# A mixture of experts with split products, tokens stationary, the second layer one tile behind, and weights loaded where the expert changes

**Profiler page.** How to read it: one execution, slowest core, us unless ns; L and a number is a source line. 1 busy time by engine, 2 the same in 40 slices (tenths; PEclk the granted TensorE clock), 3 DMA queues, 4 the chain that set the end, 5 groups by cost and what they waited for, 6 DMA issues and landing times. The chain is left out here.

```text
span 2316.3 us, 56847 instructions
## 1 busy us (share of the span) xinstructions
PE 2015.3 (87%) x24353; PEld 1729.3 (75%) x24353; DVE 991.6 (43%) x2237; ACT 687.4 (30%) x1626; POOL 441.6 (19%) x557
## 2 busy tenths in 40 slices
PE   5999999987839993998989989779898499999986
PEld 2888888857726772998879979768787488888862
DVE  3565555245773325555546545453543300000006
ACT  4101111245645533433424424220222011111113
POOL 0000000007420004444435522113000000000003
PEclk9999999998868985999989989879998699999998
DMA  6233333204114325111111100035321599999967
GB/s 256 91 110 107 118 118 118 100 22 173 65 50 169 138 96 153 47 36 58 36 46 42 41 15 4 19 115 191 121 85 57 197 354 356 354 356 356 358 231 272
DMA packets 114182, 326.00 MB, mean 141 GB/s; under 512 B 18768, under 2 KB 65456, under 8 KB 102704
## 3 DMA queue, kind: packets, MB, share of 16 engines
q1 hardware_dynamic: 81488, 245.83, 29.9%
q0 software_dynamic: 10800, 41.95, 5.0%
q10 hardware_dynamic: 21680, 35.13, 4.4%
HBM read 256.43 MB, written 66.44 MB: 139 GB/s over the span
## 5 line engine op out<-in xcount | busy, mean ns | idle before, releaser
L2778 PEld LDWEIGHTS f_pab<-f_xt,f_w 128*128 128x128 f32 x2240 | 257.2, 193 | 17.4 <-issue 17.4
L2778 PE MATMUL f_pab<-f_xt,f_w 128*128 128x128 f32 x2240 | 257.5, 276 | 0.8 <-ACT f_xt L2808 0.8
L340 PE MATMUL b_ps<-b_h_hi,b_w_lo 128*128 128x512 f32 (+1 forms) x672 | 239.7, 357 | 8.5 <-DVE b_h_lo L414 8.4
L340 PE MATMUL b_ps<-b_h_lo,b_w_hi 128*128 128x512 f32 (+1 forms) x672 | 238.9, 355 | 0.0
L340 PE MATMUL b_ps<-b_h_hi,b_w_hi 128*128 128x512 f32 (+1 forms) x672 | 238.4, 355 | 0.0
L340 PEld LDWEIGHTS b_ps<-b_h_hi,b_w_lo 128*128 128x128 f32 x672 | 128.0, 190 | 26.4 <-issue 8.6
L2034 DVE TENSOR_TENSOR q_zz<-d_two_i,q_pn 128x128 f32<-128x128 f32 x400 | 100.4, 284 | 108.3 <-PE q_pn L1887 107.2
L340 PEld LDWEIGHTS b_ps<-b_h_hi,b_w_hi 128*128 128x128 f32 x672 | 127.9, 190 | 17.7
L340 PEld LDWEIGHTS b_ps<-b_h_lo,b_w_hi 128*128 128x128 f32 x672 | 128.1, 191 | 17.3
L2793 PE MATMUL f_po<-f_w,f_act 128*128 128x512 f32 x280 | 129.0, 603 | 3.8 <-issue 1.0
L2832 DVE TENSOR_TENSOR f_act<-f_act,f_pab 128x256 f32<-128x256 f32 x35 | 14.8, 421 | 256.7 <-ACT f_act L2813 256.7
(11 more groups left out here) (483 smaller groups left out, 4642.5 us busy)
## 6 DMA issues: line engine op xcount, KB each, us to landing
f_w<-in_w SPq DMA_DIRECT2D x35, 2048.0 KB, 9.8
f_w<-in_w SPq DMA_DIRECT2D x35, 1024.0 KB, 10.0
ys_scratch<-f_out ACTq DMA_DIRECT2D x35, 512.0 KB, 9.0
b_wmod<-in_w_mod ACTq DMA_DIRECT2D x16, 1024.0 KB, 7.0
w_first<-in_w_in SPq DMA_DIRECT2D x14, 1024.0 KB, 4.8
sig_scratch<-b_stage POOLq DMA_DIRECT2D x20, 640.0 KB, 3.6
c_bc<-row_scratch SPq DMA_DIRECT2D x20, 512.0 KB, 4.0
su_scratch<-d_stage SPq DMA_DIRECT2D x16, 640.0 KB, 3.0
```

Of the source, the lines that this page charges most:

```text
L340: mm = pe.matmul(ps[j % 2][:, n, 0:width], rounded(wt[:, j // 2, k, (j % 2) * P:(j % 2 + 1) * P]), rounded(ht[:, k, first:first + width]), ...
L2778: mm = pe.matmul(pab[:, b, w, f * P:(f + 1) * P], w13[:, b, w, k, f * P:(f + 1) * P], xt[:, b, k], start=(k == 0), stop=(k == KD - 1))
```

**Timings so far.**

| what | value |
|---|---|
| median of 3 runs | 2314.49 us (2310.81 to 2320.63) |
| the profiled execution: time, span | 2318.17 us, 2316.3 us |
| mean granted TensorE clock | 0.922 |
| busy share of PE, DVE, ACT, POOL | 87%, 43%, 30%, 19% |
| DMA over the span | 326.00 MB, mean 141 GB/s |
| first weight load of the experts issued | 1824.10 us from the start |
| last store of the experts issued | 2252.5 us from the start |

**Reference program.**

```python
D_MODEL, N_EXPERTS, D_EXPERT = 1024, 16, 256
expert_id = g_sel[:, None] * EXPERTS_PER_GROUP + top_i
combine = jnp.sum(jax.nn.one_hot(expert_id, N_EXPERTS) * top_w[..., None], axis=1)
a = jnp.einsum('nd,edf->nef', t, p['moe_w1'])
b = jnp.einsum('nd,edf->nef', t, p['moe_w3'])
act = jax.nn.silu(a) * b * combine[..., None]
return jnp.einsum('nef,efd->nd', act, p['moe_w2'])
```

**Change tried.** The experts' products are computed in split form: x, h, w13 and w2 each as hi and lo, three fp32r products for one. The tokens are stationary and 512 columns of weights move. ScalarE makes the hi parts, VectorE the lo parts of w13, x and h, and GpSimd those of w2, anew for every tile. The hidden rows h are now transposed on TensorE too. TensorE's order in turn q is the first layer of tile q, the transposes of h of q-1 and of x of q+1, and the second layer of q-1. The raw weights have one buffer (in `c.y`, free by then), loaded in two halves of w13 and one w2, only where `fresh` says that the tile's expert differs from that of the tile before; the split w13 lies in a ring of six quarter slots, the split w2 in two buffers. The order of w13 in DRAM follows the new halves, the loops are unrolled, and `gate2`, `fgain` and a scratch tile move to other places.

```diff
@@ phase_e_route
+            do(dve.memset(differs[:, 0:1], 1.0))
+            do(dve.tensor_tensor(differs[:, 1:SLOT_TILES], owner[0:1, 1:SLOT_TILES], owner[0:1, 0:SLOT_TILES - 1], ALU.not_equal))
+            do(dve.tensor_copy(c.fresh[:, :], differs[:, :]))
@@ phase_f_experts
-    RING = 2
-        w13 = sb("f_w13", [P, RING, 2, KD, DEXP])
-        w2 = sb("f_w2", [P, RING, 2, D])
...
+    PARTS, SLOTS = 4, 6
+        w13 = flat[:, 0:4 * D].rearrange("p (c n) -> p c n", c=PARTS)
+        w2 = flat[:, 4 * D:6 * D].rearrange("p (f n) -> p f n", f=2)
+        w13_hi, w13_lo = sb("f_w13_hi", [P, SLOTS, 2, 512]), sb("f_w13_lo", [P, SLOTS, 2, 512])
+        w2_hi, w2_lo = sb("f_w2_hi", [P, 2, 2, D]), sb("f_w2_lo", [P, 2, 2, D])
+        xt_hi, xt_lo = sb("f_xt_hi", [P, 2, 4, P]), sb("f_xt_lo", [P, 2, 4, P])
+        ht_hi, ht_lo = sb("f_ht_hi", [P, 2, P]), sb("f_ht_lo", [P, 2, P])
...
+                fresh = sp.value_load(c.fresh[0:1, q:q + 1], min_val=0, max_val=1)
+                for half in range(2):
+                    wait_reuse(sp, w13_split, max(0, PARTS * (q - 1) + 2 * half + 2))
+                    sp.dma_start(w13[:, 2 * half:2 * half + 2].rearrange("p c n -> p (c n)"),
+                                 io["w13"][bass.ds(e, 1), half].rearrange("o p n -> p (o n)"), cond=fresh).then_inc(w13_in[half], 16)
+                wait_reuse(sp, w2_split, 2 * q)
+                sp.dma_start(w2[:, :, :].rearrange("p f n -> p (f n)"),
+                             io["w2"][bass.ds(e, 1)].rearrange("o p k n -> p (o k n)"), cond=fresh).then_inc(w2_in, 16)
...
+            def low_w2(q):
+                for f in range(2):
+                    pool.wait_ge(w2_hi_set, 2 * q + f + 1)
+                    pool.tensor_tensor(rounded(w2_lo[:, q % 2, f]), w2[:, f], w2_hi[:, q % 2, f], ALU.subtract).then_inc(w2_split, 1)
...
+                if 2 <= q + 1 <= LAST:
+                    gather(q + 1)
+                low_w2(q)
...
+            def first(q):
+                wait_reuse(pe, prod_set, max(0, q - 1))
+                for part in range(PARTS):
+                    slot = (PARTS * q + part) % SLOTS
+                    if part % 2 == 0:
+                        pe.wait_ge(xt_split, 2 * q + part // 2 + 1)
+                    pe.wait_ge(w13_split, PARTS * q + part + 1)
+                    for kk in range(2):
+                        k = 2 * part + kk
+                        for n, (xt, wt) in enumerate(((xt_hi, w13_lo), (xt_hi, w13_hi), (xt_lo, w13_hi))):
+                            mm = pe.matmul(pab[:, q % 2].rearrange("p w f -> p (w f)"), rounded(xt[:, k // 4, k % 4]), rounded(wt[:, slot, kk]),
+                                           start=(k == 0 and n == 0), stop=(k == KD - 1 and n == 2))
+                    mm.then_inc(part_used, 1)
+            def second(q):
+                pe.wait_ge(ht_split, q + 1)
+                wait_reuse(pe, out_act, q)
+                wait_reuse(pe, out_dve, q)
+                for f in range(2):
+                    pe.wait_ge(w2_split, 2 * q + f + 1)
+                    for n, (ht, wt) in enumerate(((ht_hi, w2_lo), (ht_hi, w2_hi), (ht_lo, w2_hi))):
+                        for half in range(2):
+                            mm = pe.matmul(po[:, half], rounded(ht[:, f]), rounded(wt[:, q % 2, f, 512 * half:512 * half + 512]),
+                                           start=(f == 0 and n == 0), stop=(f == 1 and n == 2))
+                mm.then_inc(o_ready, 1)
...
+            for q in range(SLOT_TILES + 1):
+                if q <= LAST:
+                    first(q)
+                if q >= 1:
+                    turn_h(q - 1)
+                if q + 1 <= LAST:
+                    turn_x(q + 1)
+                if q >= 1:
+                    second(q - 1)
+            def high_w13(q, part):
+                n = PARTS * q + part
+                if part % 2 == 0:
+                    act.wait_ge(w13_in[part // 2], 16 * q + 16)
+                wait_reuse(act, part_used, max(0, n - SLOTS + 1))
+                act.activation(rounded(w13_hi[:, n % SLOTS].rearrange("p k n -> p (k n)")), w13[:, part], ACT.Copy).then_inc(w13_hi_set, 1)
+            def high_w2(q, f):
+                if f == 0:
+                    act.wait_ge(w2_in, 16 * q + 16)
+                    wait_reuse(act, o_ready, max(0, q - 1))
+                act.activation(rounded(w2_hi[:, q % 2, f]), w2[:, f], ACT.Copy).then_inc(w2_hi_set, 1)
...
+            for q in range(SLOT_TILES + 2):
+                if 2 <= q:
+                    evict(q - 2)
+                for part in range(PARTS):
+                    if q + 1 <= LAST:
+                        high_w13(q + 1, part)
+                    if part == 0 and q >= 2:
+                        store(q - 2)
+                if q <= LAST:
+                    high_w2(q, 0)
+                if 1 <= q <= SLOT_TILES:
+                    high_h(q - 1)
+                if q + 1 <= LAST:
+                    high_x(q + 1)
+                if q <= LAST:
+                    silu(q)
+                    high_w2(q, 1)
...
+            def low_w13(q, part):
+                n = PARTS * q + part
+                dve.wait_ge(w13_hi_set, n + 1)
+                dve.tensor_tensor(rounded(w13_lo[:, n % SLOTS].rearrange("p k n -> p (k n)")), w13[:, part],
+                                  w13_hi[:, n % SLOTS].rearrange("p k n -> p (k n)"), ALU.subtract).then_inc(w13_split, 1)
...
```

More of the change, by code:

```diff
@@ L2561, in phase_e_route @@
         cmp35, owner = sb("r_cmp35", [P, SLOT_TILES, NEXP]), sb("r_owner", [P, SLOT_TILES])
+        differs = sb("r_differs", [1, SLOT_TILES])
         slotf = sb("r_slotf", [P, 2, T])
@@ L2706, in phase_f_experts @@
     nc, io = c.nc, c.io
-    RING = 2
+    PARTS, SLOTS = 4, 6
+    LAST = SLOT_TILES - 1
     with ExitStack() as ctx:
@@ L2711, in phase_f_experts @@
         sem = semaphores(nc, ctx, "f_")
-        w13 = sb("f_w13", [P, RING, 2, KD, DEXP])
-        w2 = sb("f_w2", [P, RING, 2, D])
-        xg, xt, out = sb("f_xg", [P, RING, D]), sb("f_xt", [P, RING, KD, P]), sb("f_out", [P, RING, D])
-        act_t = sb("f_act", [P, RING, 2, P])
+        flat = c.y[:, :, :].rearrange("p k t -> p (k t)")
+        w13 = flat[:, 0:4 * D].rearrange("p (c n) -> p c n", c=PARTS)
+        w2 = flat[:, 4 * D:6 * D].rearrange("p (f n) -> p f n", f=2)
+        xg = flat[:, 6 * D:8 * D].rearrange("p (b n) -> p b n", b=2)
@@ new lines, in phase_f_experts @@
+        out = flat[:, 8 * D:10 * D].rearrange("p (b n) -> p b n", b=2)
+        h = c.xa[:, :, :].rearrange("p a t -> p (a t)")[:, 3 * D:3 * D + 2 * DEXP].rearrange("p (b n) -> p b n", b=2)
+        w13_hi, w13_lo = sb("f_w13_hi", [P, SLOTS, 2, 512]), sb("f_w13_lo", [P, SLOTS, 2, 512])
+        w2_hi, w2_lo = sb("f_w2_hi", [P, 2, 2, D]), sb("f_w2_lo", [P, 2, 2, D])
+        xt_hi, xt_lo = sb("f_xt_hi", [P, 2, 4, P]), sb("f_xt_lo", [P, 2, 4, P])
+        ht_hi, ht_lo = sb("f_ht_hi", [P, 2, P]), sb("f_ht_lo", [P, 2, P])
@@ L2716, in phase_f_experts @@
         pt = ctx.enter_context(nc.psum_tensor("f_pt", [P, 2, 4, P], F32))
-        pab = ctx.enter_context(nc.psum_tensor("f_pab", [P, RING, 2, 512], F32))
+        ph = ctx.enter_context(nc.psum_tensor("f_ph", [P, 2, P], F32))
+        pab = ctx.enter_context(nc.psum_tensor("f_pab", [P, 2, 2, DEXP], F32))
         po = ctx.enter_context(nc.psum_tensor("f_po", [P, 2, 512], F32))
-        w13_in, w2_in, x_in = ([sem(f"{n}{i}") for i in range(RING)] for n in ("w13_in", "w2_in", "x_in"))
-        turned, ab_ready, o_ready = ([sem(f"{n}{i}") for i in range(RING)] for n in ("turned", "ab_ready", "o_ready"))
@@ L2721, in phase_f_experts @@
-        xt_set, silu_set, prod_set, out_act, out_dve, out_stored = ([sem(f"{n}{i}") for i in range(RING)] for n in (
-            "xt_set", "silu_set", "prod_set", "out_act", "out_dve", "out_stored"))
-        block = ctx.enter_context(nc.Block())
[L2724 to L2736, removed]
+        w13_in, x_in, out_stored = ([sem(f"{n}{i}") for i in range(2)] for n in ("w13_in", "x_in", "out_stored"))
@@ new lines, in phase_f_experts @@
+        w2_in, w13_hi_set, w13_split, w2_hi_set, w2_split = (sem(n) for n in ("w2_in", "w13_hi_set", "w13_split", "w2_hi_set", "w2_split"))
+        x_turned, xt_hi_set, xt_split, part_used, ab_ready = (sem(n) for n in ("x_turned", "xt_hi_set", "xt_split", "part_used", "ab_ready"))
+        silu_set, prod_set, h_turned, ht_hi_set, ht_split = (sem(n) for n in ("silu_set", "prod_set", "h_turned", "ht_hi_set", "ht_split"))
+        o_ready, out_act, out_dve = sem("o_ready"), sem("out_act"), sem("out_dve")
@@ L2740, in _ @@
             for q in range(SLOT_TILES):
-                i, b = divmod(q, RING)
                 e = sp.value_load(c.owner[0:1, q:q + 1], min_val=0, max_val=NEXP - 1)
[L2743 to L2746, removed]
+                fresh = sp.value_load(c.fresh[0:1, q:q + 1], min_val=0, max_val=1)
@@ L2748, in _, with gather @@
         @block.gpsimd
         def _(pool):
+            def gather(q):
```

(113 more changed lines are left out.)

**Outcome.** The edit cost 5.4% of the run time.

The changed kernel takes 2441.56 us (median of 4 runs, 2434.87 to 2449.74) against 2317.56 us for the kernel before: 1.054 times as long (95% interval 1.049 to 1.059), 124 us more.

A forecast was written before the change was run, and what follows sets the result against it. ScalarE at 9.8 us a tile, plus roughly 8 us of waiting for each of 15 loaded tiles, made 463 us, plus some 5 and about 10, against 413: 65 us slower. Forecast 2370 us, a little under that sum, range 2300 to 2435.

The forecast's parts named there:

- this chain: Expert stage, sync queue: w13 loads of tile q+1 stand behind tile q's w2 load, which waits for GpSimd's second subtraction.
- The price of a load: Expert stage: a tile with a load waits roughly 8 us more, for each of 15 tiles, 120 us.
- a late w2: Loaded tiles of the expert stage: the w2 load coming late adds about 1.5 us.
- The 4.8: Loaded tiles: 1 MB of w13 lands 4.8 us after its request, so ScalarE has stood for 6 to 7 us.
- The turn without a load: Expert stage: ScalarE's 8.6 us of work, with waits and a store, makes a tile without a load take 9.8 us.
- The sum: Expert stage: 35 x 9.8 + 120 = 463, plus some 5 and about 10, against 413: 65 us slower.
- The clock: Expert stage: a clock that falls in the gaps costs about 10 us.
- TensorE's gain: Expert stage: 36 split matmuls at 7.9 us a tile, with ten transposes 9.2, against 11.8 us a tile before.
- The other side: Expert stage: loads overlap more, stage 394 us, kernel 2296 us; chance of faster by over 0.5% was 0.2.

**Why the prediction was right in direction and too small.**

**The main cause.** The requests for the next expert's w13 stand on the in-order sync queue behind a w2 request that waits for GpSimd's subtractions, and ScalarE, in order too, needs that w13 first thing in its next turn. With the w13 requests alone moved ahead of the w2 request the kernel went from 2441.6 to 2351.4 us: 90 of the 124 us. With the token gather issued one turn earlier as well it took 2305.5 us, 0.9975 times the kernel before (95% interval 0.9957 to 0.9994). In the changed kernel itself TensorE waited only 16 us for gathers; that wait grew to 89 us once the weights came early, so it is what the new order ran into.

**The mechanism was forecast.** The prediction named this chain (w13 behind w2, w2 behind GpSimd, ScalarE and the second layer standing behind it) and said slower, 2370 us, range to 2435. It came out 2441.6.

**The price of a load was right, its parts were not.** It said about 8 us for each of 15 loaded tiles, from 6 to 7 us until the first half of w13 lands, 1 for the second half and 1.5 for a late w2; those make 8.5 to 9.5, so the 8 was rounded down. With 15 loads left out the kernel was 112 us faster, 7.5 us each; with 19 added it was 154 us slower, 8.1 each. ScalarE stood up to 10.3 us, since a half of w13 landed 7.6 us after its request and not 4.8; for the second half it stood another 0.45 us, and for w2 1.0 us in the whole stage. The 4.8 came from loads of 1 MB in an earlier stage, where the DMA engines were busy 0.32 of the time; here two halves and a gather of 512 KB were under way together, and the engines were busy 0.91 of the time until the half landed. That the sum of the parts came out near the forecast is in part luck.

**The turn without a load was mis-sized, and this is the step that failed.** "A tile without a load takes 9.8 us", said the prediction, from ScalarE's 8.6 us of work and its waits. It applied the chain (w13 behind w2, w2 behind GpSimd) only where weights are loaded. But a skipped request waits in the queue just as a real one does. With no loads after the first tile the turns were still 12.2 us apart: about 4.9 us of copies, 5.5 of two subtractions on GpSimd, 1.8 until the sync queue is through to the next w13. That is 2.4 us more than forecast on each of 35 turns, 84 us, and more than the 11.8 us a tile of the kernel before: even with no weights to load after the first tile there was no gain (2329.1 us against 2317.6). The sum was 463 + 15 = 478 us for a stage that took 556; 478 + 84 is 562. The order alone is worth 1.3 us of such a turn: with one load and w13 ahead of w2 the turns were 10.9 us apart and the kernel took 2284.3 us. With all 16 loads, w13 ahead and the gather early, a turn without a load took 9.7 us. So 9.8 us was about right for the work, though it was ScalarE's sum and TensorE's 9.7 us filled the turn there; the closed loop of waits was the term left out. The loop also gives the length of the changed stage: from the first loaded turn's copy of w13 (1860.44) to the last one's (2308.03) there are 14 pairs of turns of 32.0 us each, and two loops of 12.2 with one landing of 7.6 are 32.0.

**Going under the sum made it worse.** The sum gave 65 us over the median of before, 2379 us; the forecast was 2370. The term left out pointed the other way.

**The clock was charged for nothing.** About 10 us were put down for a clock that falls in the gaps. It did fall: in the gap of a loaded turn, while TensorE has nothing to do, PEclk goes from 1.00 to 0.50 (2.4 to 1.2 GHz), and the second layer takes 4.5 to 5.5 us instead of 3.0. With idle transposes put into the gaps the clock held at 1.00 in six of the 15, and there the next turn's first copy still came 12.7 to 13.2 us after the loaded turn's, against 12.7 to 12.9 where it fell. The second layer was not on the loop that sets the turn, and the kernel's time did not move (2440.6 us).

**TensorE's gain was real and unused.** Dense split products cost about what the prediction said: the work of a turn without a load keeps TensorE busy for 9.7 us, where 9.2 were forecast. In the changed kernel TensorE no longer set the pace.

**The other side came with the order.** The prediction also named a case of loads that overlap more: 4 us for a loaded tile, 9.4 for the others, the kernel at 2296 us. The change as it stood did not reach it. With w13 ahead of w2 and the gather one turn earlier the turns took 9.7 us, those with a load 13.5, and the kernel 2305.5.

**What to carry to other kernels.**

Walk a loop through the waits of all engines and queues before adding up the work of any one: the turn is the longest closed loop, and a transfer that is skipped still holds its place in an in-order queue. Put requests on a queue in the order in which their buffers come free and their data is needed, so that an early one never stands behind a late one. Before a lower clock or an idle engine is charged, ask whether that engine lies on the loop.

**What the runs showed of the hardware that was not expected.**

- A DMA whose condition is false costs next to nothing itself: 0.07 us on the sync queue for a skipped w2 and 0.45 for the two halves of w13, and ScalarE started 0.09 us after the issue of a skipped pair began.
- From the w2 request to that of the next w13 it was 1.5 us on the sync queue in a loaded turn (1978.76 to 1980.28); two register reads stand between them in the program. The Trainium skill, "DMA: Bandwidth & Descriptors", section "Latency and other measured facts", gives a floor of about 600 ns for a `tensor_load`; if a register read here is such a load, two would be 1.2 us, an estimate by that page. The 1.5 us agree in size; no run here took the reads away.
- Two halves of 1 MB requested within 1 us did not land one after the other: ScalarE got the first 7.6 us after the request and waited only 0.45 us more for the second, after 2 us of copies. Until the first landed 327 GB/s were moved, 2.5 MB, about what both halves and the gather beside them hold (2.6 MB).
- GpSimd's subtraction of 1,024 took 3.07 us where it began while VectorE was subtracting from SBUF to SBUF (1972.83, VectorE until 1973.62), and 2.43 us right after (1976.07). The Trainium skill, "SBUF — State Buffer", section "SBUF: two separate sides", says that a VectorE instruction with two SBUF inputs that starts first holds the port pair that it shares with GpSimd for its whole length. The 0.64 us more agree in size with a wait for the 0.79 us that VectorE still had to go; no run here took the overlap away.
- TensorE's granted clock did not fall as soon as the work stopped, nor rise as soon as it began. Windows of the changed kernel around one gap (TensorE stopped at 1984.2 and went on at 1994.2; 1.00 is 2.4 GHz, 0.50 is 1.2):

```profile
1985.00:1986.00 1.00, 0.00 (x0) 0.00 (x0) 0.00 (x0) 0.00 (x0) 0.00 (x0) 1.00 1.02 344
...
1994.00:1996.00 2.00, 1.82 (x4) 1.49 (x5) 1.70 (x4) 1.76 (x4) 2.00 (x1) 0.50 0.00 0
...
1998.00:2000.00 2.00, 2.00 (x10) 1.65 (x9) 0.69 (x1) 0.60 (x1) 1.38 (x2) 1.00 0.14 25
```

PEclk is still 1.00 in the window at 1985, when TensorE has nothing to do; it is 0.50 when the second layer begins, and 1.00 again in the window from 1998.
